# A sixth expert buffer, used once, laid over the tokens' rows, the last gate and the final norm's weight

## The chip, the cores and the metric

The kernel runs on one core of a Trainium2 chip. The metric is the device time of one execution in microseconds.

## The reference

One layer of a diffusion backbone over 128 context tokens and 256 latent tokens, model width 1024, all in float32:

```
x += gate_mix * Mixer(mod(RMSNorm(x)))
x += gate_ffn * MoE(mod(RMSNorm(x)))
y  = RMSNorm(x) * final_g
```

`gate_mix` and `gate_ffn` come from a conditioning vector, one for the context tokens and one for the latent tokens. The mixture has 64 experts of width 256 and one shared expert. Each token goes to 8 experts:

```
act    = silu(t @ w_gate_e) * (t @ w_up_e) * gates
routed = act @ w_down_e
shared = (silu(t @ w_gate_s) * (t @ w_up_s)) @ w_down_s
```

All 64 experts have work. Each has 1024 x 256 weights for gate, as many for up and 256 x 1024 for down: 1 MiB (1.049 MB) each, so 192 MiB of expert weights are read once.

## The kernel before, in words

The first 316 us of the span are adaLN, the mixer and its output projection. The residual rows x are in `x_sb` (12 KB of each partition, from 0), `gate_ffn` follows at 24 KB and `final_g_sb` at 32 KB. The space in between is used by other things. Then come routing, the shared expert and the experts.

**Blocks.** The experts are worked in 33 blocks, in an order written out by hand (`ORDER0`, `ORDER`, line 36): 17 blocks of two experts, then two groups of eight blocks with 15 experts, where the third block (H) has one expert. In the text expert x is the x-th in this order. More groups would follow only if tokens were left over. The last group is a call of its own with an ending.

For block i, TensorE (`block_turn`, line 1534) does gate and up (`gate_up`, line 1445), the transposes of the token rows of block i+1 (`turn_tokens`, line 1433), down of block i-1 (`down`, line 1464), the transposes of the activation (line 1553), the slot numbers of a later block, and the placing of block i-1's rows back to the tokens (`place`, line 1473). GpSimd gathers the rows of a block's tokens from `h2_dram` two blocks ahead (`gather`, line 745). ScalarE and VectorE evacuate and form the activation; VectorE adds the placed rows to `ffn_acc` (line 2068).

**The ring.** Five buffers hold an expert's gate and up (`gu`, 16 KB of a partition) and down (`dn`, 8 KB). SyncE (SP) issues all loads of weights from one queue, in a fixed order (lines 538 to 562). `SLOT0` and `SLOT` say which buffer an expert has; `earlier` gives the expert before it in that buffer. `load_gu` waits until that one's gate and up are done, `load_dn` until its down is done. Buffer 4 lies where the shared expert's weights are, so that its first user, expert 3, waits for the shared gate and up (`sh_mm`) and the shared down (`shd_mm`). The loads of the experts 0, 2 and 4 are issued first (`FIRST_LOADS`), ahead of the routing. After them SP waits for `passes_ready`, and each later block issues its gate and up loads and then the down loads of the block before.

```
SLOT0 = [(0, 3, 1, 4, 2)[x % RING] for x in range(EPG0)]
SLOT = [(0, 3, 1, 4, 2)[(EPG0 + x) % RING] for x in range(EPG)]
```

**The ending.** At the start of the last block's turn VectorE multiplies `ffn_acc` by `gate_ffn` and adds it to `x_sb` (`sums_in`, line 2038, six operations), then makes two placing matrices, and only then the block's activation `act_sb` (line 2010), which TensorE transposes next. Before its sums it waits until the placed rows are in:

```
dve.wait_ge(S["place_out"], 6 * i - 6)
dve.wait_ge(S["ffn_gate_loaded"], 16)
```

TensorE's ending (`place_ending`) places the last two blocks, `ending_sums` adds them to x, ScalarE sums the squares and VectorE scales by `final_g_sb` (line 2091). SP stores the three tiles of rows.

`gate_ffn` is broadcast to all partitions from `gate_dram` by GpSimd (line 666) in the mixer's stage; `final_g_sb` is loaded by ScalarE (line 963) after the merge. The residual x is read by the second norm (`squares` line 972, `xhat2`) and then not again until `sums_in`.

Of the kernel before, what the change touches and what calls it, by code (L numbers as in the profile page):

```python
# [71 lines left out]
def hybrid_step(nc, x_prompt, x_sample, cache_k, cache_v, state_f, state_b, c, c_ctx,  # L72
# [5 lines left out]
    with ctx:  # L78
# [127 lines left out]
        gu = [at(f"gu{i}", [P, 4096], ring[i]) for i in range(RING)]  # L206
        dn = [at(f"dn{i}", [P, 2048], ring[i] + 16) for i in range(RING)]
        xhat2 = at("xhat2", [P, TT, D], EX + 150.5)
        h2_row = at("h2_row", [P, TT, D], EX + 150.5)
# [64 lines left out]
        rpb_dram = nc.dram_tensor("rpb_dram", (7 * H, GW * P), F32, kind="Internal").ap()  # L274
        gate_dram = nc.dram_tensor("gate_dram", (2, 2 * D), F32, kind="Internal").ap()
        h2_dram = nc.dram_tensor("h2_dram", (NTOK, D), F32, kind="Internal").ap()

# [29 lines left out]
        for n, (kind, i) in enumerate(chunks):  # L307
# [15 lines left out]
            sh_mm sh_silu sh_act sh_at_mm sh_at shd_mm shd_evac shared_loaded shared_dn_loaded early_mm  # L323
            dve_step pool_turn sp_turn num_step onehot_ready idx_mm idx_ready xgt_mm x_first x_second silu_done act_ready
            at_mm a_ready y_ready x2_ready y_done out_stored dn_half y_half y_low place_made place_mm place_out""".split()}
# [3 lines left out]
        rows_loaded = [sem(f"rows_loaded{t}") for t in range(TT)]  # L329
        gu_ready = [sem(f"gu_ready{i}") for i in range(RING)]  # L330
        dn_ready = [sem(f"dn_ready{i}") for i in range(RING)]

# [65 lines left out]

        SLOT0 = [(0, 3, 1, 4, 2)[x % RING] for x in range(EPG0)]
        SLOT = [(0, 3, 1, 4, 2)[(EPG0 + x) % RING] for x in range(EPG)]  # L400
        assert EPG % RING == 0
# [66 lines left out]
        def _(sp):  # L468
# [32 lines left out]
            def load_gu(x, group, e):  # L501
                k, y = slot_of(x, group is None), earlier(x, group is None)
                if group is None:
                    if y is not None:
                        sp.wait_ge(S["gu_used"], y + 1)
                    elif k == RING - 1:
                        sp.wait_ge(S["sh_mm"], TT)
                    elif k == RING - 2:
                        sp.wait_ge(S["sides_mm"], 1)
                        sp.wait_ge(S["h2_stored"], 16 * TT)  # L510
                else:
                    sp.wait_ge(S["gu_used"], group * EPG + (EXPERTS_AHEAD + y + 1))
                    sp.sem_inc(S["sp_turn"], 1)
                for g, w in enumerate((w_gate_e, w_up_e)):
                    sp.dma_start(gu[k][:, 2048 * g:2048 * g + 2048],
                                 w[0, e].rearrange("a (p k) n -> (a p) (k n)", k=KD)).then_inc(gu_ready[k], 16)

            def load_dn(x, group, e):
                k, y = slot_of(x, group is None), earlier(x, group is None)
                if group is None:  # L520
                    if y is not None:
                        sp.wait_ge(S["dn_used"], y + 1)
                    elif k == RING - 1:
                        sp.wait_ge(S["shd_mm"], 2 * TT)
                else:
                    sp.wait_ge(S["dn_used"], group * EPG + (EXPERTS_AHEAD + y + 1))
                    sp.sem_inc(S["sp_turn"], 1)
                sp.dma_start(dn[k][:, :], w_down_e[0, e].rearrange("a (p k) n -> (a p) (k n)", k=2)).then_inc(dn_ready[k], 16)

# [8 lines left out]
            for n, x in enumerate(FIRST_LOADS):  # L538
                load_gu(x, None, slice(n, n + 1))
                load_dn(x, None, slice(n, n + 1))  # L540
            sp.wait_ge(S["passes_ready"], 1)
            late = []
# [9 lines left out]
            with sp.Fori(1, last_group(passes) + 1) as b:  # L552
                late = [(x, expert_at(bass.ds(b * (2 * BPG) + (SEQ_AHEAD + n - 2 * BPG), 1))) for x, n in sides_of(BPG - 1, False)]
                for u in range(BPG):
                    now = [(x, expert_at(bass.ds(b * (2 * BPG) + (SEQ_AHEAD + n), 1))) for x, n in sides_of(u, False)]
                    for x, e in now:
                        load_gu(x, b, e)
                    for x, e in late:
                        load_dn(x, b - 1 if u == 0 else b, e)
                    late = now  # L560
            for x, n in sides_of(BPG - 1, False):
                load_dn(x, last_group(passes), expert_at(bass.ds(last_group(passes) * (2 * BPG) + (SEQ_AHEAD + n), 1)))
            for t in range(TT):
                sp.wait_ge(S["y_done"], t + 1)
                sp.dma_start(out_rows(t), x_sb[:, t, :]).then_inc(S["out_stored"], 16)
            sp.wait_ge(S["out_stored"], 16 * TT)

        @block.gpsimd
        def _(pool):
# [90 lines left out]

            def spread_rows(dst, n, loaded):
                pool.dma_start(dst[:, :, :], gate_dram[:, D * n:D * n + D].unsqueeze(0).to_broadcast([P, 2, D])).then_inc(loaded, 16)
# [79 lines left out]
            def gather(i, u, first):  # L742
                pool.wait_ge(S["idx_ready"], i + 1)
                pool.sem_inc(S["pool_turn"], 1)
# [24 lines left out]
        def _(act):  # L769
# [296 lines left out]
        def _(pe):  # L1066
# [369 lines left out]
            def gate_up(u, b, first):  # L1436
                experts = turns[first][u]
                for x in experts:
                    pe.wait_ge(gu_ready[slot_of(x, first)], turn_of(x, None if first else b) * 32)
                for k in range(KD):  # L1440
                    for x in experts:
                        wide = gu[slot_of(x, first)][:, :].rearrange("p (g k n) -> p g k n", g=2, n=FE)
                        for at_x in tiles_of(x, u, first):
                            cols = slice(k * CAP + at_x.start, k * CAP + at_x.stop)
                            mm = pe.matmul(bank[2 + odd(u, first)][at_x, :].rearrange("p (g n) -> p g n", g=2), x_t[:, cols], wide[:, :, k, :],  # L1445
                                           start=(k == 0), stop=(k == KD - 1))
                        if k == KD - 1:
                            mm.then_inc(S["gu_used"], 1)

            def down(u, b, first, outs=(bank[5], bank[6])):  # L1450
# [7 lines left out]
                for half in range(2):  # L1458
                    for k in range(2):
                        for x in experts:  # L1460
                            wc = slice(k * D + 512 * half, k * D + 512 * half + 512)
                            for at_x in tiles_of(x, u, first):
                                cols = slice(k * CAP + at_x.start, k * CAP + at_x.stop)
                                mm = pe.matmul(outs[half][at_x, :], a_t[:, cols], dn[slot_of(x, first)][:, wc], start=(k == 0), stop=(k == 1))  # L1464
# [118 lines left out]
        def _(dve):  # L1583
# [535 lines left out]
```

## Time and profile before

| | |
|---|---|
| median of 3 runs | 883.41 us (883.3 to 884.45) |
| the profiled execution | 883.54 us |
| its span, first to last instruction | 881.8 us |
| TensorE busy | 836.1 us, 95% |
| VectorE busy | 478.7 us, 54% |
| ScalarE, GpSimd busy | 27%, 10% |
| moved by DMA | 283.06 MB, mean 321 GB/s |
| mean granted clock of TensorE | 0.986 |

The profile is one execution. Times of rows are microseconds from the start of the span. TensorE's row of weight loads (PEld) overlaps its row of matmuls (PE). A queue row (SPq, ACTq) is the issue of a transfer, and "to landing" is the time from the issue until all of it has landed.

### The profile page before, as it was taken

What the parts mean: (1) busy time and instruction counts of PE and PEld (TensorE: products, weight loads), DVE (VectorE), ACT (ScalarE), POOL (GpSimd) and SP (SyncE); (2) the same over time, 40 slices, a digit from 0 to 9 for tenths busy, and PEclk for the clock granted to TensorE, in tenths of its full rate; (3) what the DMA queues carried; (4) which work ended last, traced back from release to release, by engine and by line L of the source; (5) the groups of instructions that cost most, each with busy time, mean ns of one, the idle gap of its engine ahead of it and who ended that gap; (6) DMA issues with size and microseconds to landing.
All of it is one profiled execution on the core that took longest, in us unless ns stands there. A gap on an engine that the chain in (4) does not pass through costs nothing.

```text
span 881.8 us, 13284 instructions
## 1 busy us (share of the span) xinstructions
PE 836.1 (95%) x4926; PEld 492.3 (56%) x4926; DVE 478.7 (54%) x994; ACT 234.9 (27%) x384; POOL 87.7 (10%) x201
## 2 busy tenths in 40 slices
PE   4799999999999999999999999999999999999993
PEld 2387886889999874444444444444444443444441
DVE  1462374587667446255746464544646454555575
ACT  2437653344433232212111111112111111112122
POOL 7420000000000251000000000000000000000000
PEclk9799999999999999999999999999999999999997
DMA  9984867822343558599999999999999999999951
GB/s 355 354 266 159 314 263 287 212 97 97 97 143 113 212 239 326 228 389 420 421 418 420 419 420 419 419 419 420 421 419 420 419 421 417 420 420 418 421 229 71
DMA packets 70988, 283.06 MB, mean 321 GB/s; under 512 B 14340, under 2 KB 30784, under 8 KB 43920
## 3 DMA queue, kind: packets, MB, share of 16 engines
q1 hardware_dynamic: 55344, 260.06, 73.7%
q0 software_dynamic: 6880, 17.64, 5.4%
q10 hardware_dynamic: 8704, 4.54, 2.0%
q8 instruction: 40, 0.66, 0.3%
q14 instruction: 20, 0.16, 0.0%
HBM read 281.40 MB, written 5.53 MB: 325 GB/s over the span
## 4 chain that ended last, share of the span: by engine, by line
PE 81%; DMA 13%; DVE 3%; POOL 1%; issue 1%; ACT 0%; SPq 0%; DVEq 0%; POOLq 0%; ACTq 0%
PE bank L1445 22%; DMA gu<-in_w_up_e_dram 11%; PE bank L1464 10%; PE bank L1075 8%; PE bank L1473 8%; PE bank L1077 8%; PE bank L1076 8%; PE bank L1433 3%; DMA chunk_raw<-in_w_ada_dram 2%; PE bank L1317 2%; PE bank L1097 2%; PE bank L1130 1%; PE bank L1361 1%; PE bank L1553 1%; PE bank L1167 1%
## 5 line engine op out<-in xcount | busy, mean ns | idle before, releaser
L1445 PE MATMUL bank<-gu,x_t 128*32 128x512 f32 (+2 forms) x1440 | 233.6, 594 | 7.4 <-DMA gu<-in_w_up_e_dram 6.9
L1445 PEld LDWEIGHTS bank<-gu,x_t 128*32 128x32 f32 (+2 forms) x1440 | 74.5, 122 | 149.3 <-issue 143.7
L2068 DVE TENSOR_TENSOR ffn_acc<-ffn_acc,bank 128x512 f32<-128x512 f32 x186 | 116.5, 682 | 7.8 <-PE bank L1473 6.8
L1464 PE MATMUL bank<-dn,a_t 128*32 128x512 f32 (+2 forms) x720 | 120.3, 596 | 0.0
L1036 ACT ACTIVATE silu_sb<-bank 128x256 f32<-128x256 f32 x33 | 12.7, 385 | 320.6 <-PE bank L1445 320.6
L2010 DVE TENSOR_TENSOR act_sb<-silu_sb,bank 128x256 f32<-128x256 f32 x33 | 13.9, 421 | 148.2 <-ACT silu_sb L1036 148.2
L1075 PE MATMUL bank<-h_hi,chunk_lo 128*128 128x384 f32 x240 | 84.9, 354 | 0.0
L1077 PE MATMUL bank<-h_hi,chunk_hi 128*128 128x384 f32 x240 | 81.1, 338 | 0.0
L1076 PE MATMUL bank<-h_lo,chunk_hi 128*128 128x384 f32 x240 | 81.1, 338 | 0.0
L447 DVE TENSOR_TENSOR chunk_lo<-chunk_raw,chunk_hi 128x2048 fp32r<-128x2048 f32 x25 | 57.1, 2289 | 41.1 <-ACT chunk_hi L441 41.0
L2060 DVE SCALAR_TENSOR_TENSOR y_lo<-bank,slot_gate,y_hi 128x512 fp32r<-128x512 f32 x66 | 49.4, 748 | 54.4 <-ACT y_hi L1026 54.2
L745 POOL DMA_INDIRECT xg<-h_dram,slot_tok x33 | 33.0, 1000 | 448.0 <-DVE slot_tok L1882 420.6
L1464 PEld LDWEIGHTS bank<-dn,a_t 128*32 128x32 f32 (+2 forms) x720 | 34.1, 122 | 63.1 <-issue 63.1
L1026 ACT ACTIVATE y_hi<-bank,slot_gate 128x512 fp32r<-128x512 f32 x66 | 45.4, 688 | 79.0 <-PE bank L1464 79.0
L1473 PE MATMUL bank<-y_hi,place_r 128*128 128x512 f32 x192 | 63.0, 408 | 0.0
L1473 PE MATMUL bank<-y_lo,place_r 128*128 128x512 f32 x192 | 59.6, 391 | 0.0
L441 ACT ACTIVATE chunk_hi<-chunk_raw 128x2048 fp32r<-128x2048 f32 x25 | 47.7, 1913 | 42.4 <-PE bank L1077 42.3
L1075 PEld LDWEIGHTS bank<-h_hi,chunk_lo 128*128 128x128 f32 x240 | 45.5, 190 | 7.2 <-issue 5.4
L1076 PEld LDWEIGHTS bank<-h_lo,chunk_hi 128*128 128x128 f32 x240 | 45.7, 190 | 0.2
L1077 PEld LDWEIGHTS bank<-h_hi,chunk_hi 128*128 128x128 f32 x240 | 45.6, 190 | 0.0
L1433 PEld LDWEIGHTS bank<-ident,xg 128*128 128x128 f32 x264 | 28.5, 140 | 26.3 <-issue 26.3
L1473 PEld LDWEIGHTS bank<-y_lo,place_r 128*128 128x128 f32 x192 | 36.0, 188 | 6.5
(349 smaller groups left out, 1015.0 us busy)
## 6 DMA issues: line engine op xcount, KB each, us to landing
gu<-in_w_gate_e_dram SPq DMA_DIRECT2D x64, 1024.0 KB, 19.0
gu<-in_w_up_e_dram SPq DMA_DIRECT2D x64, 1024.0 KB, 22.7
dn<-in_w_down_e_dram SPq DMA_DIRECT2D x64, 1024.0 KB, 21.5
chunk_raw<-in_w_ada_dram SPq DMA_DIRECT2D x24, 1024.0 KB, 8.9
chunk_raw<-in_w_in_dram SPq DMA_DIRECT2D x18, 1024.0 KB, 6.3
chunk_raw<-in_w_out_dram SPq DMA_DIRECT2D x4, 1024.0 KB, 5.1
chunk_raw<-in_w_pa_dram SPq DMA_DIRECT2D x2, 1024.0 KB, 5.0
chunk_raw<-in_w_pb_dram SPq DMA_DIRECT2D x2, 1024.0 KB, 5.0
```

The costliest lines, as they stand in the source:

```text
L441: act.activation(chunk_hi[j % HIGHS][:, :], chunk_raw[slot[n]][:, :], ACT.Copy).then_inc(S["chunk_high"], 1)
L447: dve.tensor_tensor(chunk_lo[slot[n]][:, :], chunk_raw[slot[n]][:, :], chunk_hi[j % HIGHS][:, :].bitcast(F32), ALU.subtract).then_inc(S["c ...
L1026: act.activation(y_hi[:, half * 512:half * 512 + 512], bank[outs[half]][:, :], ACT.Copy, scale=slot_gate[:, col:col + 1]).then_inc(S["y_re ...
L1075: pe.matmul(out, left[1], right[0], start=start, stop=False)
L1076: pe.matmul(out, left[0], right[1], start=False, stop=False)
L1077: return pe.matmul(out, left[0], right[0], start=False, stop=stop)
L1433: mm = pe.transpose(bank[k // 4][:, (k % 4) * P:(k % 4 + 1) * P], xg[odd(u, first)][:, k * P:(k + 1) * P], ident[:, :])
L1445: mm = pe.matmul(bank[2 + odd(u, first)][at_x, :].rearrange("p (g n) -> p g n", g=2), x_t[:, cols], wide[:, :, k, :], start=(k == 0), stop ...
L1464: mm = pe.matmul(outs[half][at_x, :], a_t[:, cols], dn[slot_of(x, first)][:, wc], start=(k == 0), stop=(k == 1))
L1473: return pe.matmul(out[:, :], matrix[:, at_t * P:(at_t + 1) * P], y[:, halves[half]], start=start, stop=stop)
L2060: dve.scalar_tensor_tensor(y_lo[:, cols], bank[outs[half]][:, :], slot_gate[:, col:col + 1], y_hi[:, cols].bitcast(F32), ALU.mult, ALU.sub ...
L2068: dve.tensor_tensor(ffn_acc[t][:, cols], ffn_acc[t][:, cols], out[:, :], ALU.add).then_inc(S["place_out"], 1)
```

## The change

Expert 3 gets a sixth buffer that is used once. Its gate half is the first 8 KB of `x_sb`, its up half is `gate_ffn`, and its down weights lie in the last 4 KB of `x_sb` and in `final_g_sb`. The other experts go round the five buffers in the order 0, 3, 1, 2, 4, without expert 3, so that expert 5 is the first in buffer 4, and the experts 6, 7 and 8 follow 0, 1 and 2. From expert 9 on each expert follows the one five places before it, as it did.

SP stores x to a new DRAM tensor `x_dram` behind the first loads, and expert 3's load waits for `xhat2` and for these stores. Behind the last group's loop SP issues `gate_ffn` and the three tiles of x, ahead of the down loads of the last block, and `final_g` behind them. `sums_in` waits for all four transfers (16 * (TT + 1) = 64), and VectorE waits for `final_g` ahead of the last scaling. GpSimd's load of `gate_ffn` and its wait for the input projection are gone, as is ScalarE's load of `final_g`. The semaphores that count the turns of SP and GpSimd become one.

```
+        gu_once = at("gu_once", [P, 2, 6 * D], 0)
+        dn_once = at("dn_once", [P, 2, 6 * D], 8)
+        x_dram = nc.dram_tensor("x_dram", (NTOK, D), F32, kind="Internal").ap()
...
-            dve_step pool_turn sp_turn num_step
+            dve_step turn_step num_step
...
-        gu_ready = [sem(f"gu_ready{i}") for i in range(RING)]
-        dn_ready = [sem(f"dn_ready{i}") for i in range(RING)]
+        gu_ready = [sem(f"gu_ready{i}") for i in range(RING + 1)]
+        dn_ready = [sem(f"dn_ready{i}") for i in range(RING + 1)]
...
-        SLOT0 = [(0, 3, 1, 4, 2)[x % RING] for x in range(EPG0)]
-        SLOT = [(0, 3, 1, 4, 2)[(EPG0 + x) % RING] for x in range(EPG)]
+        IN_TURN, ONCE = (0, 3, 1, 2, 4), 3
+        SLOT0 = [RING if x == ONCE else IN_TURN[(x - (x > ONCE)) % RING] for x in range(EPG0)]
+        SLOT = [IN_TURN[(EPG0 - 1 + x) % RING] for x in range(EPG)]
+        def gate_up_part(k):
+            if k == RING:
+                return gu_once[:, :, 0:2048].rearrange("p g (k n) -> p g k n", n=FE)
+            return gu[k][:, :].rearrange("p (g k n) -> p g k n", g=2, n=FE)
+        def down_part(k):
+            return dn_once[:, :, 0:D] if k == RING else dn[k][:, :].rearrange("p (k n) -> p k n", k=2)
...
                     elif k == RING - 1:
                         sp.wait_ge(S["sh_mm"], TT)
+                    elif k == RING:
+                        sp.wait_ge(S["xhat2"], TT)
+                        sp.wait_ge(S["out_stored"], 16 * TT)
...
             for n, x in enumerate(FIRST_LOADS):
                 load_gu(x, None, slice(n, n + 1))
                 load_dn(x, None, slice(n, n + 1))
+            for t in range(TT):
+                sp.wait_ge(S["out_done"], TT + t + 1)
+                sp.dma_start(x_dram[t * P:(t + 1) * P, :], x_sb[:, t, :]).then_inc(S["out_stored"], 16)
             sp.wait_ge(S["passes_ready"], 1)
...
+            sp.wait_ge(S["dn_used"], ONCE + 1)
+            sp.dma_start(gate_ffn[:, :, :], gate_dram[:, D:2 * D].unsqueeze(0).to_broadcast([P, 2, D])).then_inc(S["ffn_gate_loaded"], 16)
+            for t in range(TT):
+                sp.dma_start(x_sb[:, t, :], x_dram[t * P:(t + 1) * P, :]).then_inc(S["ffn_gate_loaded"], 16)
             for x, n in sides_of(BPG - 1, False):
                 load_dn(x, last_group(passes), expert_at(bass.ds(last_group(passes) * (2 * BPG) + (SEQ_AHEAD + n), 1)))
+            sp.dma_start(final_g_sb[:, :], final_g.rearrange("(a n) -> a n", a=1).to_broadcast([P, D])).then_inc(S["late_loaded"], 16)
             for t in range(TT):
                 sp.wait_ge(S["y_done"], t + 1)
                 sp.dma_start(out_rows(t), x_sb[:, t, :]).then_inc(S["out_stored"], 16)
-            sp.wait_ge(S["out_stored"], 16 * TT)
+            sp.wait_ge(S["out_stored"], 32 * TT)
...
-            spread_rows(gate_mix, 0, S["mix_loaded"])
-            pool.wait_ge(S["w_mm"], NPROJ)
-            spread_rows(gate_ffn, 1, S["ffn_gate_loaded"])
+            pool.dma_start(gate_mix[:, :, :], gate_dram[:, 0:D].unsqueeze(0).to_broadcast([P, 2, D])).then_inc(S["mix_loaded"], 16)
...
-            act.dma_start(final_g_sb[:, :], final_g.rearrange("(a n) -> a n", a=1).to_broadcast([P, D])).then_inc(S["late_loaded"], 16)
...
-            dve.wait_ge(S["late_loaded"], 32)
+            dve.wait_ge(S["late_loaded"], 16)
...
-                dve.wait_ge(S["ffn_gate_loaded"], 16)
+                dve.wait_ge(S["ffn_gate_loaded"], 16 * (TT + 1))
...
+            dve.wait_ge(S["late_loaded"], 32)
             for t in range(TT):
                 dve.wait_ge(S["norm_made"], t + 1)
```

Loads, gate and up and down products take their buffer from `gu_once` and `dn_once` where the expert's buffer number is `RING`, and from the ring otherwise.

## Rows read from the trace of the kernel before

**Rows 1.** The page: busy time and share of the span.

```profile
PE 836.1 (95%) x4926; PEld 492.3 (56%) x4926; DVE 478.7 (54%) x994; ACT 234.9 (27%) x384; POOL 87.7 (10%) x201
```

**Rows 2.** Timeline of TensorE: starts of gate and up, start, duration, [idle before].

```profile
496.38 1.94 PE L1445 MATMUL bank<-gu,x_t 128*64 128x512 f32 x8
...
541.31 1.08 PE L1445 MATMUL bank<-gu,x_t 128*64 128x512 f32 x4
...
636.79 1.51 PE L1445 MATMUL bank<-gu,x_t 128*64 128x512 f32 x6 [1.20 <-DMA gu<-in_w_up_e_dram]
...
725.97 1.51 PE L1445 MATMUL bank<-gu,x_t 128*64 128x512 f32 x6
...
757.78 1.51 PE L1445 MATMUL bank<-gu,x_t 128*64 128x512 f32 x6 [1.31 <-DMA gu<-in_w_up_e_dram]
```

**Rows 3.** Waits of TensorE, 540 to 640 and 640 to 860: total, times, longest.

```profile
PE bank L1445 <- DMA gu<-in_w_up_e_dram: 5.2, 6, 1.2
...
PE bank L1445 <- DMA gu<-in_w_up_e_dram: 1.7, 2, 1.3
```

**Rows 4.** Stretches: length, PE, PEld, DVE, ACT, POOL busy, clock, DMA share, GB/s.

```profile
541.30:636.80 95.50, 90.27 (x537) 40.77 (x536) 49.18 (x107) 14.16 (x24) 6.70 (x7) 1.00 1.01 419
...
838.00:850.00 12.00, 12.00 (x64) 5.49 (x58) 7.72 (x13) 2.36 (x4) 0.00 (x0) 1.00 0.90 366
```

**Rows 5.** Stretches around the start of the full DMA engines.

```profile
368.00:376.00 8.00, 8.00 (x74) 2.99 (x67) 0.66 (x2) 0.96 (x3) 0.23 (x1) 1.00 0.03 4
376.00:398.90 22.90, 22.49 (x192) 9.05 (x192) 11.76 (x39) 2.80 (x6) 2.00 (x2) 1.00 1.00 411
```

**Rows 6.** SP's issues at 374.89 and 398.90; SP's queue, 374.8 to 398.8; us to landing.

```profile
374.89 0.34 SPq L515 DMA_DIRECT2D gu<-in_w_gate_e_dram  x1
...
398.90 0.33 SPq L515 DMA_DIRECT2D gu<-in_w_gate_e_dram  x1
...
q1 hardware_dynamic: 1163, 8.49, 85.8%
...
gu<-in_w_gate_e_dram SPq DMA_DIRECT2D x1, 1024.0 KB, 4.7
...
gu<-in_w_gate_e_dram SPq DMA_DIRECT2D x1, 1024.0 KB, 9.5
```

**Rows 7.** First gather, its time to landing, and TensorE's first transposes of its rows.

```profile
347.23 1.22 POOL L745 DMA_INDIRECT xg<-h_dram,slot_tok  x1 [15.00 <-DMA h_dram<-h_row]
...
xg<-h_dram,slot_tok POOLq DMA_INDIRECT x1, 9.2
...
359.56 1.04 PE L1433 MATMUL bank<-ident,xg 128*128 128x128 f32 x8
```

**Rows 8.** SP's down load issued at 828.92, its time to landing and the next one's.

```profile
828.92 0.33 SPq L528 DMA_DIRECT2D dn<-in_w_down_e_dram  x1
...
dn<-in_w_down_e_dram SPq DMA_DIRECT2D x1, 1024.0 KB, 20.1
...
dn<-in_w_down_e_dram SPq DMA_DIRECT2D x1, 1024.0 KB, 20.8
```

**Rows 9.** The stretch in which gate_ffn is broadcast, columns as in rows 4.

```profile
254.00:256.00 2.00, 2.00 (x13) 2.00 (x12) 1.33 (x3) 0.00 (x0) 0.00 (x0) 1.00 1.05 422
```

**Rows 10.** Timeline of the ending: VectorE's first sum, TensorE's transposes of act_sb.

```profile
849.23 1.23 DVE L2043 TENSOR_TENSOR ffn_acc<-ffn_acc,gate_ffn 128x1024 f32<-128x1024 f32 x1
...
857.92 0.39 PE L1553 MATMUL bank<-ident,act_sb 128*128 128x128 f32 x1 [0.25 <-DVE act_sb L2010]
```

**Rows 11.** Stretches with the granted clock, columns as in rows 4.

```profile
154.00:156.00 2.00, 2.00 (x9) 1.88 (x10) 2.00 (x1) 0.23 (x2) 1.17 (x2) 0.62 1.05 355
156.00:158.00 2.00, 2.00 (x8) 2.00 (x7) 1.36 (x7) 0.81 (x4) 0.00 (x0) 0.53 0.53 191
...
868.00:870.00 2.00, 0.06 (x1) 0.00 (x0) 1.97 (x3) 0.37 (x1) 0.00 (x0) 1.00 0.00 0
...
872.00:874.00 2.00, 0.00 (x0) 0.00 (x0) 1.97 (x4) 1.44 (x3) 0.00 (x0) 0.50 0.00 0
```

More of the change, by code:

```diff
@@ L323, in hybrid_step @@
             sh_mm sh_silu sh_act sh_at_mm sh_at shd_mm shd_evac shared_loaded shared_dn_loaded early_mm
-            dve_step pool_turn sp_turn num_step onehot_ready idx_mm idx_ready xgt_mm x_first x_second silu_done act_ready
+            dve_step turn_step num_step onehot_ready idx_mm idx_ready xgt_mm x_first x_second silu_done act_ready
             at_mm a_ready y_ready x2_ready y_done out_stored dn_half y_half y_low place_made place_mm place_out""".split()}
@@ L512, in load_gu @@
                     sp.wait_ge(S["gu_used"], group * EPG + (EXPERTS_AHEAD + y + 1))
-                    sp.sem_inc(S["sp_turn"], 1)
+                    sp.sem_inc(S["turn_step"], 1)
                 for g, w in enumerate((w_gate_e, w_up_e)):
-                    sp.dma_start(gu[k][:, 2048 * g:2048 * g + 2048],
-                                 w[0, e].rearrange("a (p k) n -> (a p) (k n)", k=KD)).then_inc(gu_ready[k], 16)
+                    dst = gu_once[:, g, 0:2048] if k == RING else gu[k][:, 2048 * g:2048 * g + 2048]
+                    sp.dma_start(dst, w[0, e].rearrange("a (p k) n -> (a p) (k n)", k=KD)).then_inc(gu_ready[k], 16)
             def load_dn(x, group, e):
@@ L526, in load_dn @@
                     sp.wait_ge(S["dn_used"], group * EPG + (EXPERTS_AHEAD + y + 1))
-                    sp.sem_inc(S["sp_turn"], 1)
-                sp.dma_start(dn[k][:, :], w_down_e[0, e].rearrange("a (p k) n -> (a p) (k n)", k=2)).then_inc(dn_ready[k], 16)
+                    sp.sem_inc(S["turn_step"], 1)
+                src = w_down_e[0, e]
+                if k == RING:
+                    sp.dma_start(dn_once[:, :, 0:D], src.rearrange("a (p k) n -> (a p) k n", k=2)).then_inc(dn_ready[k], 16)
+                else:
+                    sp.dma_start(dn[k][:, :], src.rearrange("a (p k) n -> (a p) (k n)", k=2)).then_inc(dn_ready[k], 16)
             def expert_at(n):
@@ L659, in _ @@
             pool.wait_ge(S["gates_mm"], 16)
-            def spread_rows(dst, n, loaded):
-                pool.dma_start(dst[:, :, :], gate_dram[:, D * n:D * n + D].unsqueeze(0).to_broadcast([P, 2, D])).then_inc(loaded, 16)
-            spread_rows(gate_mix, 0, S["mix_loaded"])
-            pool.wait_ge(S["w_mm"], NPROJ)
-            spread_rows(gate_ffn, 1, S["ffn_gate_loaded"])
+            pool.dma_start(gate_mix[:, :, :], gate_dram[:, 0:D].unsqueeze(0).to_broadcast([P, 2, D])).then_inc(S["mix_loaded"], 16)
             pool.wait_ge(S["merge_done"], KD)
@@ L743, in gather @@
                 pool.wait_ge(S["idx_ready"], i + 1)
-                pool.sem_inc(S["pool_turn"], 1)
+                pool.sem_inc(S["turn_step"], 1)
                 pool.indirect_dma_start(xg[odd(u, first)][:, :], None, h2_dram[:, :],
@@ L1441, in gate_up @@
                     for x in experts:
-                        wide = gu[slot_of(x, first)][:, :].rearrange("p (g k n) -> p g k n", g=2, n=FE)
+                        wide = gate_up_part(slot_of(x, first))
                         for at_x in tiles_of(x, u, first):
@@ L1460, in down @@
                         for x in experts:
-                            wc = slice(k * D + 512 * half, k * D + 512 * half + 512)
                             for at_x in tiles_of(x, u, first):
                                 cols = slice(k * CAP + at_x.start, k * CAP + at_x.stop)
-                                mm = pe.matmul(outs[half][at_x, :], a_t[:, cols], dn[slot_of(x, first)][:, wc], start=(k == 0), stop=(k == 1))
+                                mm = pe.matmul(outs[half][at_x, :], a_t[:, cols], down_part(slot_of(x, first))[:, k, 512 * half:512 * half + 512], start=(k == 0), stop=(k == 1))
                             if half == 1 and k == 1:
```

## The prediction

> **What bounds the kernel now.** I read the page first, then the starts of the blocks, then the transfers. The page shows TensorE busy for 95% of the span [rows 1], and in the stage of the experts the DMA engines move a flat 420 GB/s [rows 4]. Two resources are close to full in the same stage, so the question is which is last where. A block of two experts whose weights are there takes TensorE 14.98 us (the third start after 496.38 is 541.31) [rows 2]. The same block needs six loads of 1.049 MB, 6.29 MB, which is 14.98 us at 420 GB/s, and a gather of token rows on top. So the transfers are slower than TensorE by the gather, about a microsecond a block, until the blocks with one expert give it back. That shows late. From 541.31 to 636.79 six blocks take 95.48 us in place of 89.8, and from 725.97 to 757.78 two take 31.81 in place of 29.9 [rows 2]. TensorE's idle time before gate and up, put down to the up-projection's load, is 5.2 and 1.7 us [rows 3]; counted by starts the loss is 5.7 and 1.9, **7.6 us** in all. This is the most that an earlier stream can give back. Everywhere else in the stage TensorE ends last.
>
> The profiled execution took 883.54 us around a span of 881.8; the median of the three runs is 883.41, so the sum below is made against 883.54 and lowered by 0.1.
>
> **The lead: removes waits.** Expert 3 gets a place of its own. Its gate and up no longer wait for the shared expert's place, expert 5 takes that place instead of waiting for expert 0's, and every expert up to 8 is loaded one turn sooner. From expert 9 on each load waits for the same block of TensorE as before. The gain is thus not a longer ring, but one expert's 3.15 MB moved ahead of the crowded stretch, 7.5 us of stream at 420 GB/s [rows 4].
>
> How much of the 7.5 us survives? The DMA engines were idle from 368 to 376 and full from 376 on [rows 5]. Expert 3's down and expert 5's gate and up now go into the time before 374.9, where there is room: from the end of the stores near 350 there are eight loads (expert 1 and 3 whole, expert 5's gate and up) and some gathers, about 23 us of work for 25 us. But expert 9 still can't be asked for before block 2's gate and up end, at 398.9 [rows 6]. In the kernel before, that load took 9.5 us to land; one issued into idle engines, at 374.9, took 4.7 [rows 6]. So the old queue at 398.9 was only 9.5 - 4.7 = 4.8 us deep. The bytes agree: from 374.8 to 398.8 SP issued ten loads, 10.49 MB, and its queue moved 8.49 [rows 6]; 2.0 MB are left, 4.8 us. Take 7.5 us away from it and it runs dry 2.7 us too early. **The stream is ahead by 4.8 us, not by 7.5.** After that the queue gains about a microsecond each block and stays full to the end, so 4.8 us reaches the stalls: it takes 4.8 of the 7.6 us. Bounds: 3.3 (the 1.4 us from an issue at 374.9 to full engines after 376 also lost) and 7.5 (nothing lost). I take 4.8, the difference of two rows of the same kind of load. Term: **-4.8 us**.
>
> **The stores of x: adds three transfers.** 3 x 0.52 MB to DRAM are issued by SP behind the nine first loads, about 3.7 us of the DMA engines [rows 4]. They share the engines with the rows of h2, which the first gather waits for: GpSimd stood 15 us for them and issued the gather at 347.23, which took 9.2 us, to 356.5; TensorE wanted it at 359.56 [rows 7]. Three microseconds cover that. I expect h2 about 0.7 us later and the gather slower by 1 to 1.5 us, as expert 3's loads now run beside it. Cost nothing; if the cover is gone, 1 to 2 us, as all of TensorE's later starts and expert 9's load shift with it. Expert 3's load queued on SP behind the wait for these stores is issued near 350, still sooner than its old 356; expert 1's down stands behind it and is due only a block later. Bounds of the term: 0 and 2.
>
> **Moved: gate_ffn, final_g.** The 1.05 MB broadcast from GpSimd at 250 and the 0.52 MB from ScalarE leave stages in which TensorE had no DMA wait, and a wait of GpSimd that nobody waited for goes with it: nothing gained. Both stand in SP's queue at the end now. final_g is issued behind the last down load and is used by the very last operations: nothing lost. The wait of the sums and the shared counter of turns are only semaphores: nothing.
>
> **The readback: adds a wait.** gate_ffn and x, 1.05 + 1.57 = 2.62 MB, are issued right after the down load that SP issues at 828.92 and ahead of the next one. The load at 828.92 took 20.1 us and landed at 849.0; the next, issued at 830.6, took 20.8, one load's 2.4 us behind it [rows 8]. A queue is served in its order, so the four transfers land after it by 2.62 MB at 420 GB/s = 6.2 us; a broadcast of gate_ffn ran at 422 GB/s, so its form costs no more [rows 9]. They are there at 855.3. VectorE began to multiply the sums by gate_ffn at 849.23 and the new wait is for all four [rows 10]. It starts **6.0 us** late. Behind it on VectorE stand six operations, two matrices and act_sb, for which TensorE already waits at 857.92 [rows 10]. There is no slack in this chain; nearly all of what follows shifts by 6.0. Does the lead help here? No: TensorE and the stream move ahead together, by 4.8 us each, so the queue in front of the readback is as deep as before. Only lead that TensorE cannot use would shorten it, and 4.8 is under 7.6. The two last down loads land 6.2 us later too, and the products that need them come 6.0 us later. Bounds: 0 (the rows in time) and 7; I take 6.0, by the landing and the start. Term: **+6.0 us**.
>
> The Trainium skill, "DMA: Bandwidth & Descriptors", section Specifications, gives about 358 GB/s as what one core has of HBM. An estimate by that page would make the readback 7.3 us and the whole weight stage DMA-bound in every block. The trace moves 419 to 420 GB/s for whole stages [rows 4], so the row decides and the term stays.
>
> **The clock.** In those 6 us TensorE has nothing to do. After its last product, which ends just past 868, the granted clock was 1.00 up to 870 and 0.50 from 872 on [rows 11]: an idle stretch of this size can end at the lower of the two levels, 1.2 GHz. What follows the new gap is the 10 us of TensorE from 857.92 to 868, nearly all on the path. From 154 to 158 it worked at 0.62 and 0.53, which cost (0.38 + 0.47) x 2 = 1.7 us before the level was full again [rows 11]. Term: **+1.6 us**, slightly under, since a part of the ending is VectorE's; bounds 0 and 4 (the lower level held through most of the ending).
>
> **Sum.** -4.8 + 0 + 6.0 + 1.6 = +2.8 us; 883.54 + 2.8 - 0.1 = **886.2 us**. A measurement of this kernel can tell about 0.2%, 1.8 us, from no change: limits 881.6 and 885.2.
>
> **Rivals.**
> (a) As above, the clock staying at its full level: +1.2 us, 884.6. It decides at the length of the gap; the six microseconds speak against it. 0.19.
> (b) The whole lead of 7.5 us arrives, because at 398.9 the queue isn't dry: -7.5 + 6.0 and 0 to 1.6 for the clock, so 881.9 to 883.5, not slower. It needs other work in the queue from 396 to 400, such as late stores or gathers. For it: the old queue never ran dry after 376 [rows 5]. Against: 4.8 us of depth and 7.5 taken out. 0.12.
> (c) **Faster:** the rows are back in time. The mechanism is the queue in front of the readback: it must be 14 us deep or less where it was 20.1 [rows 8]. The price of the readback is then 0 and the time 878.6. It turns at VectorE's start, 849.23 relative to TensorE. For it: from 838 to 850 the engines move 366 GB/s and are 90% busy, so some have room and the landing is that of the slowest [rows 4]. Against: the two old loads there land a full load's time apart [rows 8]. 0.11.
> (d) The first gather comes after TensorE wants it, through the stores: +1.5 us more, 887.7. Cover of 3 us speaks against. 0.09.
> (e) The change doesn't give a lead: the stream runs at its rate whatever its start, and the idle time at 396 eats all. Then 0 + 6.0 + 1.6: 891.0. 0.04.
>
> **How the numbers follow.** The forecast has 0.45; its own range, with the lead from 3.3 to 5.5 and the clock from 1 to 2.5, is 884.9 to 888.6. Faster: all of (c) and a little of (b), 0.14. Same: most of (b), three quarters of (a) and the low edge of the forecast, 0.30. Slower: the rest, 0.56. The range leaves out (c), (e) and the top of (d): 881.5 to 889.0.
>
> **What would show each step.** Lead: idle DMA engines for 2 to 5 us ahead of 400, expert 9's gate load landing in 4.7 us rather than 9.5, and TensorE's waits on the up load falling from 6.9 us to about 2.5. If they fall to nothing, (b). Readback: a wait of VectorE before line 2043's multiplication of about 6 us, ended by a DMA; none is (c). Clock: a mean granted clock under 1.00 in the windows after that gap. Stores: an idle time of TensorE before the first transposes of xg is (d). The prediction is wrong if TensorE's waits fall by under 3 or over 6.5 us, or VectorE's new wait is outside 5 to 7 us.

## The result, and the profile after

| | before | changed |
|---|---|---|
| median, runs on the same chip | 883.41 us (7 runs) | 888.94 us (7 runs, 886.63 to 890.45) |
| the profiled execution | 883.54 us | 888.94 us |
| its span | 881.8 us | 887.2 us |
| moved by DMA | 283.06 MB | 286.20 MB |
| TensorE's mean granted clock | 0.986 | 0.98 |

The ratio is 1.0062, interval 1.0043 to 1.0082: slower by 5.5 us, where 2.8 was forecast. The page, against [rows 1], shows 3.6 us more of busy TensorE for the same 4926 matmuls:

```profile
PE 839.7 (95%) x4926; PEld 494.4 (56%) x4926; DVE 478.6 (54%) x994; ACT 234.8 (26%) x384; POOL 86.9 (10%) x200
```

**Accounting by the starts of the blocks.** First TensorE's timeline of the changed kernel, with the first block, some of those of [rows 2] and the last one; then the first and the last block of the kernel before.

```profile
368.43 1.92 PE L1469 MATMUL bank<-gu,x_t 128*32 128x512 f32 x16
...
542.12 4.08 PE L1469 MATMUL bank<-gu,x_t 128*64 128x512 f32 x18
...
633.98 7.09 PE L1469 MATMUL bank<-gu,x_t 128*64 128x512 f32 x32 [1.14 <-DMA gu<-in_w_up_e_dram]
...
754.92 7.09 PE L1469 MATMUL bank<-gu,x_t 128*64 128x512 f32 x32 [1.82 <-DMA gu<-in_w_up_e_dram]
...
844.16 5.37 PE L1469 MATMUL bank<-gu,x_t 128*64 128x512 f32 x24
```

```profile
367.63 2.78 PE L1445 MATMUL bank<-gu,x_t 128*32 128x512 f32 x24
...
847.01 2.37 PE L1445 MATMUL bank<-gu,x_t 128*64 128x512 f32 x10
```

The first block starts 0.80 us later, the last one 2.85 us sooner, so the stage is 3.65 us shorter. Of the steps longer than a block's 14.96 us by more than 0.1, there were eight before, 7.60 us too long together; three are left now, 3.95 us. From the last block's start to the end of the span it takes 43.01 us in place of 34.76. Four numbers make the difference of the spans: +0.8 ahead of the experts, -3.65 in their stage, and +8.25 in the ending, which falls into 6.3 us of waiting and 1.95 us of slower work. The 0.8 is there before anything of the change has run: it comes from the first 56 us, in which the granted clock stays at its lower level for 13.7 us instead of 10.2. Over the profiles of this study the first block starts anywhere from 364.8 to 370.5. So from here on I also compare kernels by **first block to end of span**: 514.14 us before, 518.74 now.

**The lead.** TensorE's waits of the changed kernel, 540 to 650 and 650 to 860, against [rows 3]:

```profile
PE bank L1469 <- DMA gu<-in_w_up_e_dram: 1.9, 2, 1.1
...
PE bank L1469 <- DMA gu<-in_w_up_e_dram: 1.8, 1, 1.8
```

That is 3.7 us where 6.9 stood. And stretches of the changed kernel, columns as in [rows 4]:

```profile
368.00:376.00 8.00, 8.00 (x71) 2.55 (x70) 0.00 (x0) 0.98 (x2) 0.46 (x1) 1.00 0.70 284
...
396.00:400.00 4.00, 4.00 (x41) 1.37 (x34) 1.84 (x13) 0.39 (x1) 0.00 (x0) 1.00 0.33 127
400.00:401.00 1.00, 1.00 (x14) 0.53 (x15) 0.84 (x2) 0.42 (x1) 0.00 (x0) 1.00 0.54 82
401.00:402.00 1.00, 1.00 (x16) 0.32 (x12) 0.60 (x2) 0.18 (x1) 0.00 (x0) 1.00 0.59 238
```

From 368 to 376 the DMA engines now move 284 GB/s where they moved 4 [rows 5]. But the queue runs dry ahead of the next load that waits as before, expert 9's, issued at 399.70 after block 2's gate and up: from 396 to 402 the engines are idle for 4 x 0.67 + 0.46 + 0.41 = 3.5 us. This idle stretch takes about half of the 7.5 us moved ahead. From 396 to 397 the engines are 94% busy, in the next two microseconds 33% and 5%, and then idle until the issue: the queue was dry some 2.4 us ahead of the issue, and the other 1.2 us passed between the issue and full engines.

What is left of the lead can be read off what SP's queue moved from 316 us on (packets, MB, share of the engines). The first two lines go to 28 us behind the start of the first block (395.63 before, 396.43 changed), the last two to 60 us behind it; the kernel before stands first each time:

```profile
q1 hardware_dynamic: 3051, 22.25, 69.0%
...
q1 hardware_dynamic: 4012, 26.72, 82.0%
...
q1 hardware_dynamic: 4736, 34.53, 75.7%
...
q1 hardware_dynamic: 5503, 37.62, 82.2%
```

Less the 1.57 MB of the stores of x, the changed kernel's weights are 2.90 MB ahead and then 1.52 MB, which is 6.9 and 3.6 us at 420 GB/s. 450 us behind that start they are 1.49 MB ahead, 3.5 us (191.22 and 188.16 MB). So the stretch around 400 takes half of the lead, the rest stays to the end, and TensorE's stage is shorter by nearly that.

**The stores of x.** GpSimd's first gather and TensorE's first transposes of its rows, against [rows 7]:

```profile
348.95 1.23 POOL L770 DMA_INDIRECT xg<-h_dram,slot_tok  x1 [15.94 <-DMA h_dram<-h_row]
...
360.36 1.04 PE L1457 MATMUL bank<-ident,xg 128*128 128x128 f32 x8
```

The gather is issued 1.7 us later, 0.8 of it the later start. It landed at 358.57, 1.8 us ahead of the transposes, and these follow TensorE's earlier work without idle time: the stores cost nothing.

**The readback.** SP's timeline, then VectorE's first multiplication by gate_ffn, then TensorE's transposes of act_sb, against [rows 8, 10]:

```profile
822.51 3.87 SPq L550 DMA_DIRECT2D dn<-in_w_down_e_dram  x2
826.63 0.39 SPq L587 DMA_DIRECT2D gate_ffn<-gate_dram  x1
827.06 6.86 SPq L589 DMA_DIRECT2D x_sb<-x_dram  x3
835.06 6.38 SPq L550 DMA_DIRECT2D dn<-in_w_down_e_dram  x2
```

```profile
852.69 1.23 DVE L2066 TENSOR_TENSOR ffn_acc<-ffn_acc,gate_ffn 128x1024 f32<-128x1024 f32 x1 [6.36 <-DMA x_sb<-x_dram]
```

```profile
861.38 0.70 PE L1576 MATMUL bank<-ident,act_sb 128*128 128x128 f32 x2 [6.57 <-DVE act_sb L2033]
```

The last tile of x landed at 852.60, 20.8 us after its issue, and VectorE starts behind it. TensorE's idle time is nearly the same number, 6.57 less the 0.25 that it had before: the six operations of VectorE between them have no slack.

**The clock.** Stretches of the changed kernel behind that gap:

```profile
862.00:864.00 2.00, 2.00 (x6) 1.53 (x5) 1.08 (x2) 0.00 (x0) 0.00 (x0) 0.50 0.00 0
864.00:866.00 2.00, 2.00 (x6) 1.59 (x5) 0.00 (x0) 0.00 (x0) 0.00 (x0) 0.50 0.00 0
866.00:868.00 2.00, 2.00 (x10) 0.73 (x11) 0.00 (x0) 0.00 (x0) 0.00 (x0) 0.99 0.00 0
```

The granted clock was at the lower of the two levels, 1.2 GHz, from 859.2 to 866.0. The twelve placing products behind the transposes are in the chain of both kernels, first the changed one, then the one before:

```profile
862.09 4.64 PE bank L1496 x12
```

```profile
858.42 2.90 PE bank L1473 x12
```

4.64 us in place of 2.90. From the transposes of act_sb to the end it takes 25.78 us, before 23.85: 1.95 us for the clock.

### The profile page after: what moved, and what is told of

It is laid out like the page before. It is cut to its first block, busy times and chain, and to the rows that moved or that the text cites. A ratio compares the mean times of both kernels' runs of the same rounds, so it can differ in the third digit from the quotient of the medians.

```text
span 887.2 us, 13297 instructions
## 1 busy us (share of the span) xinstructions
PE 839.7 (95%) x4926; PEld 494.4 (56%) x4926; DVE 478.6 (54%) x994; ACT 234.8 (26%) x384; POOL 86.9 (10%) x200
## 2 busy tenths in 40 slices
DMA packets 71980, 286.20 MB, mean 323 GB/s; under 512 B 14436, under 2 KB 30880, under 8 KB 45040
## 4 chain that ended last, share of the span: by engine, by line
PE 82%; DMA 11%; DVE 3%; POOL 1%; issue 1%; SPq 1%; ACT 1%; ACTq 0%; POOLq 0%; DVEq 0%
PE bank L1469 23%; PE bank L1487 11%; PE bank L1496 9%; PE bank L1099 8%; PE bank L1101 7%; PE bank L1100 7%; DMA gu<-in_w_up_e_dram 5%; PE bank L1457 3%; DMA x_sb<-x_dram 2%; PE bank L1341 2%; PE bank L1121 2%; DMA bias_sb<-rpb_dram 2%; PE bank L1154 1%; PE bank L1576 1%; PE bank L1385 1%; DMA chunk_raw<-in_w_ada_dram 1%
## 5 line engine op out<-in xcount | busy, mean ns | idle before, releaser
L1487 PE MATMUL bank<-dn,a_t 128*32 128x512 f32 (+1 forms) x712 | 120.3, 597 | 0.0
L1487 PEld LDWEIGHTS bank<-dn,a_t 128*32 128x32 f32 (+1 forms) x712 | 34.0, 122 | 63.1 <-issue 63.1
```

The source lines that it names most:

```text
L1487: mm = pe.matmul(outs[half][at_x, :], a_t[:, cols], down_part(slot_of(x, first))[:, k, 512 * half:512 * half + 512], start=(k == 0), stop= ...
```

## The experiments

Each ratio is to the kernel before on the same chip, with its 95% interval. "Loss" is the sum of the steps over 14.96 us between starts of blocks (before 7.60, changed 3.95).

| kernel | ratio | loss | first block to end |
|---|---|---|---|
| before | 1 | 7.60 | 514.14 |
| changed | 1.0062 [1.0043, 1.0082] | 3.95 | 518.74 |
| changed, again | 1.0051 [1.0032, 1.0070] | 3.91 | 519.33 |
| lead alone | 0.9957 [0.9942, 0.9973] | 4.79 | 511.24 |
| readback alone | 1.0102 [1.0075, 1.0128] | 7.32 | 522.09 |
| clock kept, 48 transposes | 1.0054 [1.0035, 1.0072] | 6.51 | 517.90 |
| clock kept, 40 transposes | 1.0055 [1.0034, 1.0075] | 4.58 | 517.81 |
| once for expert 5 | 1.0054 [1.0036, 1.0073] | 2.91 | 518.36 |
| a wait for each | 1.0008 [0.9988, 1.0028] | 4.21 | 515.55 |
| readback early | 1.0030 [1.0015, 1.0045] | 11.33 | 517.96 |
| readback in time | 0.9970 [0.9953, 0.9988] | 5.27 | 511.92 |
| in time, expert 5 | 0.9958 [0.9938, 0.9977] | 3.58 | 510.19 |
| behind gate and up, expert 5 | 0.9936 [0.9912, 0.9959] | 2.85 | 510.64 |

**1. The lead alone.** The readback is left out; the ending works on the weights that lie in the buffer used once, so the output's values are not the reference's.

```diff
-            sp.dma_start(gate_ffn[:, :, :], gate_dram[:, D:2 * D].unsqueeze(0).to_broadcast([P, 2, D])).then_inc(S["ffn_gate_loaded"], 16)
-            for t in range(TT):
-                sp.dma_start(x_sb[:, t, :], x_dram[t * P:(t + 1) * P, :]).then_inc(S["ffn_gate_loaded"], 16)
...
-                dve.wait_ge(S["ffn_gate_loaded"], 16 * (TT + 1))
```

> The sixth buffer and the stores of x stay, gate_ffn and x are not read back (the ending works on what the expert's weights left there). My theory, the change is a lead of 3.7 us less a readback of 6.3 us and a clock loss of 2 us: 3.7 us under the kernel before, ratio 0.996, no wait of VectorE before the sums, TensorE's waits on the up load 3.5 to 4 us, granted clock in the ending 1.00. Rival, the lead is worth nothing and the ring's new order costs: ratio 1.000 or above. Rival, the whole 7.5 us arrive and something else eats them in the changed kernel: ratio 0.992.

TensorE's waits for the up-projection, in the whole span:

```profile
PE bank L1472 <- DMA gu<-in_w_up_e_dram: 4.4, 4, 1.6
```

0.9957, 3.8 us faster; VectorE waits for nothing in the ending, which takes 23.86 us from the transposes on. The lead is real and small. In this profile the loss falls by 2.8 us, in the changed kernel's by 3.65: over five of the six profiles with this ring and the same loads in the loop it ended between 3.9 and 4.8. The sixth, kernel 3's, ended at 6.51, of which 1.66 us is a block that worked at the lower clock for 3.4 us.

**2. The readback alone.** The ring of before; stores, moved loads and readback as changed.

```diff
-        IN_TURN, ONCE = (0, 3, 1, 2, 4), 3
-        SLOT0 = [RING if x == ONCE else IN_TURN[(x - (x > ONCE)) % RING] for x in range(EPG0)]
-        SLOT = [IN_TURN[(EPG0 - 1 + x) % RING] for x in range(EPG)]
+        ONCE = 3
+        SLOT0 = [(0, 3, 1, 4, 2)[x % RING] for x in range(EPG0)]
+        SLOT = [(0, 3, 1, 4, 2)[(EPG0 + x) % RING] for x in range(EPG)]
```

> The ring of before (five buffers, no sixth), but x stored, gate_ffn, x and final_g loaded in the ending as in the change. My theory: the wait of VectorE before the sums is 6.2 to 6.4 us and the clock falls, so 8.3 us over the kernel before, ratio 1.0095, with TensorE's waits on the up load as before, 6.9 us by idle time. Rival, the readback is cheap by itself and the change loses elsewhere (ring order, stores of x): ratio under 1.003.

Waits of TensorE in the whole span, and VectorE's row:

```profile
PE bank L1471 <- DMA gu<-in_w_up_e_dram: 6.7, 8, 1.2
PE bank L1578 <- DVE act_sb L2035: 6.5, 1, 6.5
```

```profile
852.85 1.22 DVE L2068 TENSOR_TENSOR ffn_acc<-ffn_acc,gate_ffn 128x1024 f32<-128x1024 f32 x1 [6.33 <-DMA x_sb<-x_dram]
```

1.0102, 9.0 us slower, with an interval of 6.6 to 11.3; the two medians, 890.74 and 883.61, differ by 7.1, and from the first block to the end it takes 7.95 us more. The old waits are all there, and the wait of the ending is the changed kernel's, 6.33 for 6.36, with and without a lead: the two parts don't touch each other. Added, -3.8 and +9.0 give +5.2 us; the change measured +5.5 and, again, +4.5 (0.0051 x 884.48; there the medians differ by 4.7). By the first block to the end, -2.90 and +7.95 give +5.05, and the change measured +4.60 and +5.19. So the sum holds within what these measures can tell.

**3 and 4. The clock kept.** Transposes of the identity matrix into a bank that nothing reads fill TensorE's gap in the last block, 48 in the first version and 40 in the second.

```diff
+                    if last and u == BPG - 1:
+                        pe.wait_ge(S["idx_ready"], i + 1)
+                        for n in range(48):
+                            pe.transpose(bank[7][:, 0:P], ident[:, :], ident[:, :])
```

> The changed kernel with 48 transposes of the identity into a free bank in the last block, so that TensorE works through the wait for act_sb. My theory: granted clock 1.00 in the ending, the twelve placing products behind the gap take 2.9 us instead of 4.6, and the run is 1.9 to 2.5 us under the changed kernel, 3.2 us over the kernel before, ratio 1.0036. Rival, the slow products are not the clock's but the late data's: same as the changed kernel, ratio 1.006.

> The changed kernel with 40 transposes instead of 48 in the last block, since 48 made TensorE 0.6 us late for act_sb. Theory, the clock's fall behind the wait costs 1.9 us: granted clock 1.00 from the wait to the last product, 23.8 us from the transposes of act_sb to the end of the span instead of 25.8, and the median 2 us under that of the changed kernel on the same chip. Rival, the clock costs nothing of the end because VectorE sets it: no difference.

TensorE's timeline with 40:

```profile
857.38 4.59 PE L1577 MATMUL bank<-ident 128*128 128x128 f32 x40
864.46 0.51 PE L1580 MATMUL bank<-ident,act_sb 128*128 128x128 f32 x2 [2.48 <-DVE act_sb L2037]
864.72 1.32 PE L1496 MATMUL bank<-y_hi,place_r 128*128 128x512 f32 x4
```

The mechanism shows: with 2.48 us of idle time left instead of 6.57, the clock stays at 1.00 through the whole ending, and it takes 23.87 us from the transposes on, 23.75 with 48, against 25.78 and 26.27 in the two profiles of the changed kernel. That is the old length. But from the first block to the end only 0.8 to 1.5 us are won. The profiles show where the rest went. What starts the ending is the landing of the last tile of x: VectorE began its sums 484.26 us behind the first block in the changed kernel and 484.36 in its repeat, but 485.25 with 40 transposes (855.76 - 370.51) and 484.82 with 48 (853.89 - 369.07). So it came 1.0 and 0.6 us later. By the bytes of SP's queue since 316, 450 us behind the first block, these two streams were behind by 0.16 and 0.30 MB (191.06 and 190.92 for 191.22), 0.4 and 0.7 us at 420 GB/s; what made them so is open. In kernel 3 TensorE was also late for act_sb, as it was still at its 48 transposes.

The medians show no gain: 889.15 with 40 transposes and 889.14 without on the same chip, 1.0054 with 48. The twelve runs of each spread over 8.1 and 6.7 us, and an interval of a ratio is some 1.8 us to either side, so a gain of 1 to 1.5 us is neither shown nor excluded. Both expectations, of 2 us in the median, missed in size. So the clock's price, 1.9 to 2.4 us, is read in the profile, as the length of the ending behind act_sb, and not confirmed by the medians.

**5. The buffer for expert 5.**

```diff
-        IN_TURN, ONCE = (0, 3, 1, 2, 4), 3
+        IN_TURN, ONCE = (0, 3, 1, 4, 2), 5
```

> The changed kernel, but the sixth buffer goes to expert 5 and the ring's order is that of before. My theory, the lead is limited by how deep the queue is at the first load that waits as before (expert 9: 4.8 us by landings, 3.7 seen; here expert 11, issued at 414, which took 10.5 us to land, 5.8 us deep): no idle DMA engines at 396 to 401, a shorter dry stretch near 412, TensorE's waits fall by one more microsecond, to 2.5 to 3 us, and the run is 1 us under the changed kernel, ratio to before 1.005. Rival, the lead is set by how early the sixth buffer is filled (351 in the change, 357 here): the same or less lead, same time as the changed kernel or slower.

The load that finds the queue dry is now a later one. Stretches of this kernel:

```profile
396.00:400.00 4.00, 4.00 (x41) 1.37 (x32) 1.83 (x13) 0.39 (x1) 0.00 (x0) 1.00 1.02 416
...
412.00:414.00 2.00, 2.00 (x12) 0.57 (x8) 0.63 (x4) 0.00 (x0) 0.00 (x0) 1.00 0.53 211
414.00:416.00 2.00, 2.00 (x20) 1.14 (x20) 0.91 (x2) 0.87 (x2) 0.00 (x0) 1.00 0.35 51
416.00:418.00 2.00, 2.00 (x24) 0.52 (x16) 0.53 (x2) 0.71 (x2) 0.00 (x0) 1.00 0.81 328
```

The idle time moves from 396 to 412 and is shorter, about 2.6 us for 3.5, and the loss is 1.04 us less than in the changed kernel. Yet from the first block to the end it takes 518.36 us, hardly less than 518.74. The ratios, 1.0054 and 1.0062 from two chips, couldn't tell 1 us apart. VectorE's wait says where the gain went:

```profile
DVE ffn_acc L2066 <- DMA x_sb<-x_dram: 7.6, 1, 7.6
```

The rows of x land at 852.67, where they did; VectorE is there 1.2 us sooner and waits 1.2 us longer. What TensorE gained in the stage was given back here at the transfer that the ending waits for.

**6. A wait for each transfer.** Same place of the readback; the multiplication waits for gate_ffn alone, each addition for its own tile.

```diff
-                sp.dma_start(x_sb[:, t, :], x_dram[t * P:(t + 1) * P, :]).then_inc(S["ffn_gate_loaded"], 16)
+                sp.dma_start(x_sb[:, t, :], x_dram[t * P:(t + 1) * P, :]).then_inc(rows_loaded[t], 16)
...
-                dve.wait_ge(S["ffn_gate_loaded"], 16 * (TT + 1))
+                dve.wait_ge(S["ffn_gate_loaded"], 16)
...
+                    dve.wait_ge(rows_loaded[t], 32)
```

> The changed kernel, transfers at the same place, but the sums wait for gate_ffn first and for each tile of x only ahead of the addition that reads it. My theory, the cost is one wait for the last of four landings (gate_ffn 844.3, then 847.7, 849.7 and 852.6 in the changed kernel, against 846.3, 847.6, 850.1 and 852.6 at which they are wanted): the wait falls from 6.4 to under 1 us, the clock stays up, and the run is 3.5 us under the kernel before, ratio 0.996. Rival, the transfers themselves crowd the ending (last down loads late, SP held at the issue): ratio 1.000 or above with TensorE waiting for a down load.

VectorE's timeline:

```profile
849.76 1.23 DVE L2066 TENSOR_TENSOR ffn_acc<-ffn_acc,gate_ffn 128x1024 f32<-128x1024 f32 x1 [3.46 <-DMA gate_ffn<-gate_dram]
851.02 1.22 DVE L2068 TENSOR_TENSOR x_sb<-x_sb,ffn_acc 128x1024 f32<-128x1024 f32 x1
852.28 1.23 DVE L2066 TENSOR_TENSOR ffn_acc<-ffn_acc,gate_ffn 128x1024 f32<-128x1024 f32 x1
```

1.0008: some 4 us of the 5.5 come back, but not all that I expected. I had read in the changed kernel's trace that gate_ffn landed at 844.30, in time. With a semaphore of its own it landed at 849.67, 2.5 us behind the down load ahead of it (847.17), and the tiles at 850.93, 852.17 and 853.40. The 844.30 was wrong. All four transfers of the changed kernel add to one semaphore, and a landing read off its counts can be another's. The Trainium skill, "DMA: Bandwidth & Descriptors", section "Why a DMA increments its semaphore by 16 and not by 1", says that with two DMAs in flight on one semaphore a count can be reached before the first has landed; 844.30 against 849.67 agrees, though no run here shows which transfer's counts made up the 844.30.

**7 and 8. The readback in time.** The last group of the loop is written out, so that gate_ffn is issued ahead of block 31's gate and up, two tiles ahead of the late down loads, one behind them; own waits as in 6. In 8 the buffer is expert 5's.

```diff
+                    if last and u == BPG - 2:
+                        sp.wait_ge(S["dn_used"], ONCE + 1)
+                        sp.dma_start(gate_ffn[:, :, :], gate_dram[:, D:2 * D].unsqueeze(0).to_broadcast([P, 2, D])).then_inc(S["ffn_gate_loaded"], 16)
+                    if last and u == BPG - 1:
+                        for t in range(2):
+                            sp.dma_start(x_sb[:, t, :], x_dram[t * P:(t + 1) * P, :]).then_inc(rows_loaded[t], 16)
```

> The last group's loads are written out; gate_ffn goes ahead of block 31's gate and up, two tiles of x ahead of the late down loads of the last block's turn and the third behind them, with a wait for each. There were 2.9 us or more between landing and use of these loads. Theory: no wait before the sums, and no new wait of TensorE, as 2.5 us are put ahead of the gate and up loads and 5.0 ahead of the down loads: same as with a wait for each at the old place, ratio 0.996. Rival, the spare time is gone in this kernel: TensorE waits up to 2 us on a load in the blocks 31 and 32, ratio 0.998.

> As the run with the readback in time, with the sixth buffer for expert 5. Theory, the lead is set by the dry stretch and was 1.0 us longer with expert 5: TensorE's loss by waits 2.9 us, no wait before the sums, 4.7 us under the kernel before, ratio 0.9947. Rival, the longer lead is only given to a longer wait at the end: ratio 0.996.

What VectorE still waits for in the ending, first kernel 7, then kernel 8:

```profile
DVE x_sb L2077 <- DMA x_sb<-x_dram: 0.2, 1, 0.2
...
DVE x_sb L2077 <- DMA x_sb<-x_dram: 0.3, 1, 0.3
```

0.9970 and 0.9958. The wait before the first sum is gone, the ending takes 23.85 and 23.84 us from the transposes on, and the clock doesn't fall ahead of TensorE's last product. The gate_ffn ahead of block 31 costs a step of 0.94 and 0.86 us there. So the rival of kernel 7's expectation is there too, with half of its 2 us. For each of the two, the expected ratio and the rival's both lie inside its interval, so the ratios don't decide between them. This is what rival (c) of the prediction needed.

**9. The readback early.** All four transfers ahead of the loop over the groups, one wait.

> The changed kernel with gate_ffn and x read back ahead of the loop of the groups instead of behind it. Theory, 6.2 us of stream cost the same wherever the stream ends last: no wait before the sums and no low clock there, but TensorE's waits on the up loads in the blocks 18 to 26 grow by 4 to 6.2 us; 1 to 3 us over the kernel before, ratio 1.001 to 1.003. Rival, the stream has room for them there: ratio 0.996.

TensorE's timeline and a stretch behind it:

```profile
624.88 7.38 PE L1469 MATMUL bank<-gu,x_t 128*32 128x512 f32 x48 [8.65 <-DMA gu<-in_w_up_e_dram]
```

```profile
619.00:629.00 10.00, 4.12 (x20) 1.12 (x24) 0.52 (x1) 0.00 (x0) 0.00 (x0) 0.50 1.01 418
```

1.0030. The ending has no wait, but the 6.2 us of transfers stand ahead of the tightest blocks, and TensorE waits 8.65 us at one of them; the clock falls during that wait and stays low until 629. TensorE's waits on the up load grow to 9.1 us in total, 5.4 more than in the changed kernel, and the loss to 11.33.

**10. Behind the last gate and up loads.** As 8, but gate_ffn and two tiles behind the last gate and up loads and ahead of the late down loads.

```diff
-                    if last and u == BPG - 2:
-                        sp.wait_ge(S["dn_used"], ONCE + 1)
...
                     if last and u == BPG - 1:
+                        sp.wait_ge(S["dn_used"], ONCE + 1)
```

> As the run with the readback in time and the sixth buffer for expert 5, but gate_ffn goes behind the last gate and up loads, with two tiles of x, ahead of the down loads, so that the gate and up loads of the blocks 31 and 32 aren't moved back. Theory, that takes the 0.9 us of TensorE's wait in block 31 away, and 5.0 us of spare time of the down loads cover the three transfers: 0.5 to 1 us better, ratio to before 0.995. Rival, the down loads come late by as much or VectorE waits for gate_ffn: ratio 0.996 or above.

TensorE's timeline, then VectorE's:

```profile
852.31 3.64 PE L1495 MATMUL bank<-dn,a_t 128*32 128x512 f32 x32 [1.32 <-DMA dn<-in_w_down_e_dram]
```

```profile
846.11 1.23 DVE L2074 TENSOR_TENSOR ffn_acc<-ffn_acc,gate_ffn 128x1024 f32<-128x1024 f32 x1
...
853.58 1.23 DVE L2076 TENSOR_TENSOR x_sb<-x_sb,ffn_acc 128x1024 f32<-128x1024 f32 x1 [1.20 <-DMA x_sb<-x_dram]
```

0.9936, 880.03 us: faster than both kernels, and better than the 0.995 expected. The step of block 31 is gone. But the two waits of the rival are there, in small: the down loads' slack didn't cover the transfers by 1.32 us, and VectorE waits 1.20 us for the last tile. Against kernel 8 its profile is no shorter (510.64 and 510.19 us), and the intervals overlap, so which of the two places is better stays open.

**11. The changed kernel again**, beside 4 and 10.

> The changed kernel itself once more, beside the two others. Theory: ratio 1.006, wait of VectorE 6.2 to 6.5 us, dry stretch of 3.5 us behind the second block.

1.0051, 889.14 us; VectorE's wait is 6.50 us, the clock at its lower level from 857.1 to 867.4, the loss 3.91. The DMA engines are idle for 2.6 us from 396 to 400 and 1.0 from 400 to 402. The result stands.

## Why the prediction was right, and where it was off

The sign and the structure held: two parts of opposite sign, the second larger. The result lies in the range, 2.7 us over the predicted time and 0.3 above the forecast's own range. By its steps:

- **What bounds the kernel:** right. 7.6 us was the most to be had, and the loss fell from there.
- **The lead, -4.8: mis-sized, -3.65** here and -2.8 to -3.7 over the profiles with this ring, but for kernel 3's -1.1. The depth of the queue was nearly right: it ran dry some 2.4 us ahead of the issue at 399.70, where 2.7 was worked out. What the term left out is the time from that issue to full engines. It was named as the lower bound, 1.4 us, and not counted, and it was lost almost whole, 1.2 us: the stretches from 400 to 402 show 82 and 238 GB/s. By the bytes the stream was ahead by 3.5 us from then on, and TensorE's stage got 3.65. The sign that I named, expert 9's load landing in 4.7 us, couldn't be read: the trace has no landing for it. TensorE's waits fell by 3.2 us, close to the 3 at which I would have called the prediction wrong.
- **The stores, 0:** right, no idle time ahead of the transposes; the gather's landing kept 1.8 us of its cover. Rival (d) falls.
- **Moved loads, 0:** the experiments didn't take them apart; no wait for them is in the trace.
- **The readback, +6.0: measured +6.3.** Landing and start were worked out at 855.3 and 6.0; the landing moved with the lead to 852.6. That the lead wouldn't shorten it is shown by kernel 2, with the same wait and no lead. Kernel 5 shows that it can lengthen it: there TensorE's stage was shorter by 1.15 us more, the landing was not sooner, and the wait was 7.6. That TensorE and the stream always move ahead together was too simple. Rival (c) falls; kernels 7, 8 and 10 show its condition.
- **The clock, +1.6: 1.95 in the profile**, 2.4 in the second one. Rival (a) falls by the rows at 0.50. That it costs the median as much isn't shown: kernels 3 and 4.
- **Rivals (b) and (e)** fall by the dry stretch and by kernel 1.

The errors didn't cancel: all three sizes were off to the slower side, and the range had room for them. Missing from the sum of +2.8 against the profile's +5.4: 1.15 of lead, 0.3 of wait, 0.35 of clock, and 0.8 of a start that differs from run to run. The last is chance in one profile, and no part of what the medians show; they were 5.5 apart here and 4.7 in the repeat.

## What to carry to other kernels

Count a head start not by the bytes moved ahead but by what the queue still holds when the next load that waits as before is issued: what runs dry there is lost, and so is the time until the engines are full again. A transfer put into a full queue lands one queue depth later (here 20 us), so place it by the slack between landing and use of the loads that it displaces, not by how soon it is needed. And give each transfer in flight its own semaphore: the consumer then starts with the first one, which was worth some 4 us here, and the profile's landings can be believed.

## What the runs showed of the hardware that I had not expected

SP was held by each issue of a tile of x in the full queue: the three at 827.06, 829.62 and 831.79 took 2.5, 2.1 and 2.1 us, where an issue of [rows 8] took 0.33. No wait of TensorE is put down to it; the queue in front was 20 us deep.

The clock also fell ahead of the ending where TensorE had waited: at 618.8, in the wait of 8.65 us, and in one profile (kernel 3) at 757.0 for 3.4 us, behind a wait of 2.11 us that ended at 756.3; that block's step was 1.66 us too long. The short wait of 1.82 us in the changed kernel left it at its full level.
